# A mixture-of-experts backbone step: who asks for the down weights of experts 4 to 27

## What was changed

SP's two loops and the two written-out experts lose their `next_dn` calls, so SP asks for gu alone from expert 4 to 27. The down weights of these 24 experts are asked for by ScalarE in `act_pair`, which has a new argument `loads`: after its wait for all 8 dn chunks of expert 2i+q, and ahead of its output copy, it issues both halves of expert 2i+2+q into the same buffer, on ScalarE's queue. Experts 28 to 31 stay with SP. ScalarE's loop is cut in three: pair 0 without loads, pairs 1 to 12 with, pairs 13 and 14 without. What is computed, the buffers and the sizes of the transfers are the same.

```diff
@@ -524,19 +524,13 @@
                         sp.wait_ge(s["gu_used"], base * KC + (k0 + rows))
                         load_gu_part(sp, 1, k0, k0 // 4, 16 * rows, rows)
                 with sp.Fori(int(first), AHEAD) as i:
-                    next_dn(base + i * 2, i * 2 + 2, 0)
                     next_gu(base + i * 2 + 1, i * 2 + 2)
-                    next_dn(base + i * 2 + 1, i * 2 + 3, 1)
                     next_gu(base + i * 2 + 2, i * 2 + 3)
                 fine_gu(base + AHEAD * 2 + 1, AHEAD * 2 + 2)
-                next_dn(base + AHEAD * 2, AHEAD * 2 + 2, 0)
                 fine_gu(base + AHEAD * 2 + 2, AHEAD * 2 + 3)
-                next_dn(base + AHEAD * 2 + 1, AHEAD * 2 + 3, 1)
                 with sp.Fori(AHEAD + 2, E // 2 - 2) as i:
                     next_gu(base + i * 2 - 1, i * 2)
-                    next_dn(base + i * 2 - 2, i * 2, 0)
                     next_gu(base + i * 2, i * 2 + 1)
-                    next_dn(base + i * 2 - 1, i * 2 + 1, 1)
                 next_gu(base + E - 5, E - 4)
                 next_dn(base + E - 6, E - 4, 0)
                 for e, parts in ((E - 3, ((0, 0, 2), (2, 2, 2), (1, 4, 2), (3, 6, 2))),
@@ -1144,7 +1138,7 @@
                 a.activation(xT[:, 4 * b:4 * b + 4, :].rearrange("p c s -> p (c s)"), ps[4 + b], ACT.Copy)\
                     .then_inc(s["xt_ready"], 1)
 
-        def act_pair(a, base, i, last_pair=False, turn=0):
+        def act_pair(a, base, i, last_pair=False, turn=0, loads=False):
             n = base + i
             for q in range(2):
                 a.wait_ge(s["glu_ready"], n * 2 + (q + 1))
@@ -1159,6 +1153,9 @@
                     a.activation(actT[:, 2 * b:2 * b + 2, :].rearrange("p m t -> p (m t)"), ps[(3, 1)[b]][:, 0:256],
                                  ACT.Copy).then_inc(s["actT_ready"], 1)
                 a.wait_ge(s["dn_used"], n * 16 + KC * (q + 1))
+                if loads:
+                    for hf in range(2):
+                        a.dma_start(wdn[q][hf], dn_src(i * 2 + (2 + q), hf)).then_inc(in_dn[q][hf], 16)
                 a.activation(outp[64 * q:64 * q + 64, 512:1024], ps[2][64:128, :], ACT.Copy).then_inc(s["outp_ready"], 1)
 
         @block.scalar
@@ -1344,7 +1341,10 @@
             a.wait_ge(s["gate_tr"], 1)
             a.wait_ge(s["cleared"], 2)
             a.activation(GT[0:E].rearrange("p g t -> p (g t)"), ps[6][0:E, 0:N], ACT.Copy).then_inc(s["gt_ready"], 1)
-            with a.Fori(0, E // 2 - 1) as i:
+            act_pair(a, 0, 0)
+            with a.Fori(1, E // 2 - 3) as i:
+                act_pair(a, 0, i, loads=True)
+            with a.Fori(E // 2 - 3, E // 2 - 1) as i:
                 act_pair(a, 0, i)
             act_pair(a, 0, E // 2 - 1, last_pair=True)
             a.wait_ge(s["flag"], 1)
@@ -1352,7 +1352,9 @@
             with a.If(more > S):
                 with a.Fori(1, N // S) as turn:
                     take_gathered(a, turn * (E // 2) + 1)
-                    with a.Fori(0, E // 2 - 1) as i:
+                    with a.Fori(0, E // 2 - 3) as i:
+                        act_pair(a, turn * (E // 2), i, loads=True)
+                    with a.Fori(E // 2 - 3, E // 2 - 1) as i:
                         act_pair(a, turn * (E // 2), i)
                     act_pair(a, turn * (E // 2), E // 2 - 1, last_pair=True, turn=turn)
```

## The program it belongs to

```
logits = tok @ router_w + router_b;  top 4, softmax -> gate
for each expert e of 32, for the tokens that chose it:
    gu    = xb @ w_gu[e] + b_gu[e]            # w_gu[e]: 1024 x 2048 fp32, 8 MiB
    act   = min(glu,7) * sigmoid(1.702*glu) * (clip(lin,-7,7) + 1)
    out   = act @ w_down[e] + b_down[e]       # w_down[e]: 1024 x 1024 fp32, 4 MiB
    y    += gate * out
```

## The kernel as it stood

| what | us |
|---|---|
| median of 3 runs | 1206.25 |
| lowest, highest | 1206.07, 1207.28 |
| the profiled execution's own time | 1206.84 |
| its span (first to last instruction) | 1205.0 |
| mean granted TensorE clock | 0.988 |
| PE busy | 1123.2 (93%) |
| DVE, ACT, POOL busy | 393.8, 199.2, 68.1 |
| q1, SP's queue | 454.58 MB, 90.0% of 16 engines' span |

### Profiler output for the unedited kernel

One profiled execution on the slowest core, in us unless ns is written; L12 is line 12 of the kernel. 1 busy time (PEld: TensorE's weight loads), 2 busy tenths in 40 slices (PEclk: granted clock), 3 DMA queues, 4 the chain that ended last, 5 costly groups with the idle time before them and its releaser, 6 DMA issues.

```text
span 1205.0 us, 16442 instructions
## 1 busy us (share of the span) xinstructions
PE 1123.2 (93%) x6676; PEld 510.6 (42%) x6676; DVE 393.8 (33%) x935; ACT 199.2 (17%) x458; POOL 68.1 (6%) x113
## 2 busy tenths in 40 slices
PE   4999999999999999898999999999999898989997
PEld 2886776744434333333333333344333333333432
DVE  0598887654321212121212121213212121212123
ACT  2311344423111110101010101011111111110102
POOL 1003444400000000000000000000000000000000
PEclk9999999999999999999999999999999999999999
DMA  9900746888999999999999999999999999999995
GB/s 369 386 29 10 311 174 247 311 308 327 423 413 432 432 432 427 430 429 430 431 431 430 431 430 431 419 424 432 431 431 430 431 432 430 430 432 424 427 425 243
DMA packets 39948, 456.11 MB, mean 379 GB/s; under 512 B 5168, under 2 KB 5696, under 8 KB 16352
## 3 DMA queue, kind: packets, MB, share of 16 engines
q1 hardware_dynamic: 39112, 454.58, 90.0%
q0 software_dynamic: 480, 0.80, 0.2%
q10 hardware_dynamic: 312, 0.11, 0.0%
HBM read 454.13 MB, written 1.34 MB: 378 GB/s over the span
## 4 chain that ended last, share of the span: by engine, by line
PE 50%; DMA 44%; DVE 4%; issue 1%; ACT 1%; SPq 0%; DVEq 0%; ACTq 0%
DMA ring<-in_w_gu 39%; PE bank L637 24%; PE bank L675 5%; PE bank L757 5%; DMA front<-in_w_down 3%; DMA ring<-in_ada_w 2%; PE bank L1028 2%; PE bank L592 2%; PE bank L582 1%; PE bank L752 1%; PE bank L872 1%; PE bank L767 1%; PE bank L814 1%; PE bank L887 1%; PE bank L617 1%
## 5 line engine op out<-in xcount | busy, mean ns | idle before, releaser
L637 PE MATMUL bank<-ring,front 128*64 128x512 f32 x2032 | 461.3, 609 | 36.0 <-DMA ring<-in_w_gu 36.0
L637 PEld LDWEIGHTS bank<-ring,front 128*64 128x64 f32 x2032 | 143.9, 140 | 351.2 <-issue 283.8
L1521 DVE TENSOR_SCALAR front<-bank 128x512 f32<-128x512 f32 x32 | 22.1, 692 | 481.6 <-PE bank L637 481.6
L675 PE MATMUL bank<-front 128*64 128x512 f32 x512 | 113.6, 595 | 9.5 <-ACT front L1159 9.1
L675 PE MATMUL bank<-ring,front 128*64 128x512 f32 x512 | 113.4, 595 | 5.1 <-ACT front L1159 5.1
L1151 ACT ACTIVATE front<-front 128x512 f32<-128x512 f32 x32 | 20.2, 631 | 488.1 <-DVE front L1521 488.1
L1545 DVE COPY front<-bank 64x512 f32<-64x512 f32 x32 | 21.9, 683 | 175.1 <-PE bank L675 175.1
L675 PEld LDWEIGHTS bank<-front 128*64 128x64 f32 x512 | 36.3, 137 | 76.5 <-issue 73.3
L675 PEld LDWEIGHTS bank<-ring,front 128*64 128x64 f32 x512 | 36.3, 137 | 71.9 <-issue 70.4
L592 PE MATMUL bank<-front 128*128 128x512 f32 x136 | 62.9, 605 | 1.5 <-DVE front L1545 1.5
L582 PE MATMUL bank<-front 128*128 128x128 f32 x480 | 56.0, 275 | 0.0
(11 more groups left out here) (272 smaller groups left out, 901.6 us busy)
## 6 DMA issues: line engine op xcount, KB each, us to landing
ring<-in_w_gu SPq DMA_DIRECT2D x46, 4096.0 KB
front<-in_w_down SPq DMA_DIRECT2D x30, 2048.0 KB, 19.5
ring<-in_w_down SPq DMA_DIRECT2D x28, 2048.0 KB, 20.2
ring<-in_w_gu SPq DMA_DIRECT2D x25, 2048.0 KB
ring<-in_ada_w SPq DMA_DIRECT2D x24, 1024.0 KB, 11.7
ring<-in_w_gu SPq DMA_DIRECT2D x20, 1024.0 KB
ring<-in_w_in SPq DMA_DIRECT2D x5, 2048.0 KB, 19.9
ring<-in_w_down SPq DMA_DIRECT2D x6, 1024.0 KB, 10.1
```

What stands on the lines that cost most here:

```text
L637: last = pe.matmul(ps[r][64 * hf:64 * hf + 64, :], xT[:, k, S * q:S * q + S], rows, start=False, stop=(k == order[-1]))
L675: last = pe.matmul(ps[2][64 * c:64 * c + 64, :], actT[:, m, 64 * hf:64 * hf + 64], wdn[q][hf][:, m, c * 512:(c + 1) * 512], start=(k == 0) ...
L1521: v.tensor_scalar(glu, ps[0], 7.0, None, ALU.min).then_inc(s["glu_ready"], 1)
```

## Forecast, written ahead of the run

DMA was taken to bound the kernel: bytes over rate, plus empty queue time, plus a tail. Terms -0.6 + 0 + 2.0 + 1.0 + 0 = +2.4 us gave 1208.7 us by the median, range 1204.0 to 1214.0.

## Timing with the edit

The edit hardly moved the run time (+0.47%).

The changed kernel took 1211.77 us (median of 5 runs, 1210.75 to 1214.43), before 1206.07 (5 runs, 1204.86 to 1207.28): ratio 1.0047, 95% interval [1.0033, 1.0062], 5.7 us slower. The same kernel was timed again later: ratio 1.0037 [1.002, 1.0053], 4.1 us by the medians. So it is slower, by some 4 to 6 us. The forecast was 2.4 us slower, 1208.7 by the median, with a range of 1204 to 1214 and a likeliest part of 1206.8 to 1211.3; the measured 1211.77 lies inside the range and just above the likeliest part.

A forecast was written before the change was run, and what follows sets the result against it.

The forecast's parts named there:

- What bounds the kernel: From 320 to 1187 us DMA is always busy at 429 GB/s: 29.3 us per expert against PE's 27.0.
- Part 1: ScalarE asks for the first dn half 3.4 us later, the second 0.5 later; its issues stay hidden: 0 us.
- Part 2: In steady pairs dn shares engines with gu, taking one third of the bytes; no empty time per pair.
- The rate: DMA rate with gu and dn mixed on two queues: taken as unchanged, 0 us, between -4.9 and +69.
- Part 3: Where SP's order of dn and gu turns: 2.0 us of empty DMA time at expert 28, 1.0 at 18 and 19.
- Part 4: Experts 28 to 31: same last dn transfer, PE catches up 9.2 us against 9.8; 0, up to +1 us.
- the reserve: DMA work still queued when gu is next asked for; said to fall from about 10 us to 1.3 to 3.0.
- A: Rival: nothing to be seen, engines never run empty because more work stays queued; 1206.8 us, chance 0.29.
- B: Rival: faster, two queues fill each other's gaps in the 24 mixed experts, 432 GB/s; 1202.4 us, chance 0.11.
- C: Rival: much slower, longer PE waits per pair bring the lower clock, some 8 us more; 1216.7 us, chance 0.10.

The follow-up runs named there:

- e2_turn_at_18: Changed kernel, but ScalarE asks for down weights of experts 4 to 17 only, SP from 18 on as before the change: 1207.73 us, 1.0002 of the kernel before.
- e11_turn_28_quarters: Changed kernel, but gu of expert 28 is asked for in quarters, not halves: 1211.09 us, 1.0032 of the kernel before.

## Looking back

### Why the prediction was right, and where not

**Two limits, and the later one counts.** The end of this kernel is the later of two. One is the DMA's: the last byte and some 15 us (15.2 before; 17.4 in `e2_turn_at_18`). The other is PE's: from the last gu half that PE waits for, 27 us per expert that is left. Before, gu(27)'s second half was taken up at 1061.5, as its chain has it:

```profile
1039.53 21.91 DMA ring<-in_w_gu
1061.48 7.11 PE bank L637 x32
```

Add 136.3 to 138.0 and PE could have been done at 1197.8 to 1199.5; it was DMA that set the 1205.0 (the last byte at 1189.8). With dn ahead of gu up to 27 the same half comes at 1070.6 to 1072.0, 9.1 to 10.5 later (dn's 9.8), and PE alone sets 1208.3 to 1208.6. In the changed kernel both limits lie together: the last byte is at 1194.4, which with 15.2 us gives 1209.6, and PE, with no wait in its last six experts, ends at 1209.4. Without the dip the last byte would come at about 1190.0, as in `e11_turn_28_quarters`, and DMA's end at 1205.2, but PE's stays. That is why quarters at 28 take away the dip and not the time, and why halves at 18 cost some 3 to 4 us though PE has fourteen experts to catch up.

**Step by step.** What bounds the kernel: right, q1's bytes at 429 GB/s. Part 1, the moved asks: right. ScalarE issued a dn half in 0.34 us (three of 48 took 1.6 to 2.5), ahead of the output copy, and nothing waited for that; the ask at 4 chunks changed no time. Part 2, the sharing: right, a third of the bytes by alternate packets, and no empty time in a steady pair. The rate: right, 0. In stretches of 30 us the mixed part runs at 425 to 435 GB/s, as before.

Part 3, the turn, is the term of the sum that was mis-sized. At 28 it was worked out as 2.4 to 4.1 us, and 2.0 was taken because PE "catches up a little while gu is not mixed with dn"; measured are 3.7 us in one trace and 3.3 in another, within the 2.4 to 4.1 before the discount. That discount isn't borne out, though a single trace's dip is uncertain by some 2 us. At 18 and 19 1.0 us was taken for the quarters; 0.3 was measured, and the quarters turned out to be what protects the turn, not what strains it. The 0.9 us at expert 4 (0.6 in the second trace) was not foreseen: ScalarE's first ask came at 366.93 there, SP's had come at 361.94. In sum the engines were empty for 4.9 us at the three places, 4.1 more than before, and the last byte came 4.6 us later.

Part 4 failed, and it is the step that matters: "0, up to +1" for the tail. It set PE's gain on DMA behind the turn, 9.2 us, against the dn's 9.8 and left 0.6. But the 9.8 is only what PE loses to the old order; in the old order PE was also early for its last experts by 5.5 to 7.2 us (1205.0 less 1197.8 to 1199.5), and nothing in that step asks how much of it is left. Where PE alone set the end, the spans were 1208.3 and 1208.6, so +3.3 to +3.6, with two queues and with one. The empty time and the tail are not to be added: the later limit counts.

That the measured time fell inside the range is in part luck: the sum of +2.4 was built of empty time alone, with nothing for PE's limit, and the range was wide enough to hold a loss of another origin. The premise of the forecast, that the second queue eats the reserve and so makes the turn dear, was not borne out as the cause. One queue has most of the loss with the turn at 28 (1.0028), two queues have none with the turn at 18 in quarters (1.0002). A deeper dip with two queues is seen in the traces, 3.7 and 3.3 us against 2.1 and about 1.1, but no time could be shown to hang on it. What is left between one queue and two at that turn, 1.0028 against 1.0037 and 1.0047, has intervals that overlap, so a cost of the second queue of 1 to 2 us is neither shown nor excluded there.

**The rivals.** A fell. B fell: no mixed stretch was faster. C, the lower clock: the mean clock is 0.982 against 0.988, and no steady pair shows empty time by it; but the runs of the changed kernel with the lowest clock are its slowest (0.977: 1213.93 and 1214.43; 0.982: 1210.75 and 1211.25), and so in its second timing (0.975: 1218.99, 0.979: 1215.12, against 1210.76 at 0.984). That was seen, not tested by an experiment; that a kernel in which PE sets the end has no cover for such runs is my guess at the reason. Behind the turn the clock is no rival: from 1075 to 1190 us the granted clock of the changed kernel is 1.00.

**Open.** Why the turn at 26 in quarters isn't wholly free (1.0027, with a share of 0.90 left at the turn and a wide spread of runs), why the turn at 26 with halves has medians near 1212 when its traced executions took 1210.1 and 1210.76, and whether late asks add something beside the turn. None of the kernels tried beats the one before.

### What to carry to other kernels

When transfers move to another engine's queue, look first at what that does to the order in which buffers are asked for, and where that order turns: that was most of the loss here, and where the turn stayed in its place the second queue cost nothing measurable. In a loop bound by DMA work out two ends, the last byte and the compute chain from the last wait, and see which is later; a transfer that nobody waits for must not stand ahead of one that is waited for in the last few turns. Where the order of transfers has to turn, ask for the next one in smaller pieces at that place, so that the first piece is asked for before the queue runs empty. And an empty stretch in a trace is not yet a loss: ask first which of the two ends it moves.

### What the runs showed of the hardware

With gu packets of 32 KB on one queue and dn packets of 16 KB on the other, the DMA engines took one for one (32 and 32 from 745.59 to 749.24 us), so shares went by packets, a third of the bytes for dn; the rate did not suffer: 422 GB/s from 744.5 to 749 us and 433 in the 30 us around. Whole asks were not taken in turn. A half ask is 128 packets on 16 engines, 8 for each, but the packets that start change their queue within about a microsecond: from 745.59 to 746.20 six of dn and none of gu, from 746.80 to 747.41 eleven of gu and none of dn, from 747.41 to 748.03 six of dn again, from 748.62 to 749.24 twelve of gu. The Trainium skill, DMA: Bandwidth & Descriptors, in "Queues, rings and completion order", lets an engine drain a packet of several descriptors before it turns to the next ring; in the terms of the profile's rows this case shows turns of about one 16 to 32 KB row each.
